# Attention values as a transposed product, and two modulation sections summed as rows in column tiles

## What was changed

- The value product is turned round: the values are the stationary side, the transposed probabilities move, and the result has head dimension on partitions, two heads in two column tiles of 64. It is written to where the queries were, as the branch product wants it, and the eight groups of transposes go.
- As queries now lie along the free axis, ScalarE scales the probabilities ahead of their transposes; VectorE makes the reciprocal earlier. Rounding and remainder of the outputs (`take_mixed`, `mixed_remainders`) go into the last attention unit, whose code ScalarE has once more, outside the loop; TensorE's loop over the units is written out.
- The column sums of sh2 and sc2 are four matmuls of 512 columns in four column tiles of 32; one copy brings them to `tmp` (the `stage` tile), and four small transfers lay the four rows out as columns. The second sum stands behind two chunks of the branch product.

```diff
-            def reduce_to_columns(acc, b, o):
-
-                for k in range(KC):
-                    mm = nc.tensor.matmul(bank[b][:, o + k:o + k + 1], chunk_cols(acc, k // 4, k % 4), ones[:, 0:1],
+            def reduce_to_lanes(acc):
+
+                for q in range(4):
+                    mm = nc.tensor.matmul(bank[7][q * 32:(q + 1) * 32, :], ones[:, 0:32], acc[:, q * 512:(q + 1) * 512],
                                           start=True, stop=True)
                 mm.then_inc(ada_red, 1)
 
...
-                    pe.wait_ge(exp_ok, a + 1)
+                    pe.wait_ge(prob_ok, a + 1)
                     for kt in range(t + 1):
                         for r in range(GQ):
-                            mm = nc.tensor.transpose(bank[4 + kt][:, r * P:(r + 1) * P],
+                            o = (r % 2 * 2 + r // 2) * P
+                            mm = nc.tensor.transpose(bank[4 + kt][:, o:o + P],
                                                      prob[:, r * SEQ + kt * P:r * SEQ + (kt + 1) * P], ident[:, :])
                     mm.then_inc(pT_bank, 1)
                     chunk(base, unit, k + 3, AW, (2, 3))
                     pe.wait_ge(pT_out, CREDIT + a + 1)
                     pe.wait_ge(o_out, CREDIT + a)
-                    v_cols = bass.ds(u * HD + VA, HD) if swa else slice(VB, VB + HD)
-                    for r in range(GQ):
-                        for kt in range(t + 1):
-                            o = kt * GQ * P + r * P
-                            mm = nc.tensor.matmul(bank[7][:, r * HD:(r + 1) * HD], probT[:, o:o + P],
-                                                  proj[:, kt, v_cols], start=(kt == 0), stop=(kt == t))
+                    v0 = VA + u * HD if swa else VB
+                    v_cols = slice(v0, v0 + HD)
+                    for kt in range(t + 1):
+                        for odd in range(2):
+                            o = kt * GQ * P + odd * 2 * P
+                            mm = nc.tensor.matmul(bank[7][odd * HD:(odd + 1) * HD, 0:2 * P], proj[:, kt, v_cols],
+                                                  probT[:, o:o + 2 * P], start=(kt == 0), stop=(kt == t))
                     mm.then_inc(o_bank, 1)
 
-            def transposes(first, source):
+            def merged_transposed():
 
                 for n in range(8):
-                    if first + n >= 3:
-                        pe.wait_ge(t_out, first + n - 2)
+                    pe.wait_ge(merged, 4 if n < 4 else 8)
+                    if n >= 3:
+                        pe.wait_ge(t_out, 8 + n - 2)
                     for m in range(4):
-                        mm = nc.tensor.transpose(bank[4 + (first + n) % 3][:, m * P:(m + 1) * P], source(n, m),
-                                                 ident[:, :])
+                        mm = nc.tensor.transpose(bank[4 + (8 + n) % 3][:, m * P:(m + 1) * P],
+                                                 chunk_cols(gates[:, n % 2, 0:D], n // 2, m), ident[:, :])
                     mm.then_inc(t_bank, 1)
 
-            def outputs_of(n, m):
-                pair = 4 * (n // 2) + m
-                o = QA + pair * P if pair < 8 else QB + (pair - 8) * P
-                return proj[:, n % 2, o:o + P]
-
-            pe.wait_ge(o_out, CREDIT + ATT_STEPS)
-            transposes(0, outputs_of)
-
-            pe.wait_ge(ada_used, CREDIT + 2 * ADA_SECTION)
-            reduce_to_columns(ada_b, 7, 0)
-            pe.wait_ge(t_out, 8)
+            pe.wait_ge(t_out, 4)
             for nu in range(4):
                 if nu == 2:
+                    pe.wait_ge(t_out, 8)
                     pe.wait_ge(bias_in, 1)
                     nc.tensor.matmul(bank[7][:, 64:64 + NG + NE], ones[:, :], bias_part[:, :], start=True, stop=True
                                      ).then_inc(bias_bank, 1)
                 for k in range(8):
                     chunk(K_BRANCH + 8 * nu, BRANCH0 + nu, k, GW, lhs0=8 * (nu // 2), nk=8)
-
-            def merged_of(n, m):
-                if m == 0:
-                    pe.wait_ge(merged, 4 if n < 4 else 8)
-                return chunk_cols(gates[:, n % 2, 0:D], n // 2, m)
-
-            transposes(8, merged_of)
+                    if nu == 0 and k == 1:
+                        pe.wait_ge(o_out, CREDIT + ATT_STEPS)
+                        pe.wait_ge(ada_used, CREDIT + 2 * ADA_SECTION)
+                        reduce_to_lanes(ada_b)
+
+            merged_transposed()
...
+            def lanes_to_columns(i, col):
+
+                act.wait_ge(lanes_ok, i)
+                for q in range(4):
+                    act.dma_start(cols[:, col, 4 * q:4 * q + 4], tmp[32 * q:32 * q + 1, :].rearrange(
+                        "a (p j) -> a p j", j=4)).then_inc(in_cols, 16)
+
...
+            def take_mixed(n):
+
+                k, o = 4 * (n // 2), (QA, QA + 512, QB, QB + 512)[n // 2]
+                nc.scalar.activation(hT_hi[:, k:k + 4, (n % 2) * P:(n % 2 + 1) * P],
+                                     proj[:, n % 2, o:o + 512].rearrange("p (j s) -> p j s", j=4), ACT.Copy
+                                     ).then_inc(t_hi, 1)
+
...
+                    if last and s:
+                        act.wait_ge(split_used, CREDIT + K_BRANCH - KC + 4 * s)
+                        if s == 2:
+                            act.wait_ge(o_out, CREDIT + ATT_STEPS - 2)
+                        for n in (2 * s - 2, 2 * s - 1):
+                            take_mixed(n)
...
+                    act.wait_ge(sum_ok, a + 1)
+                    for r in range(GQ):
+                        p = prob[:, r * SEQ:r * SEQ + nk]
+                        ins = nc.scalar.activation(p, p, ACT.Copy, scale=sm[:, 6, r:r + 1])
+                    ins.then_inc(prob_ok, 1)
...
             for i in range(4 * 8):
+                if i == 10:
+                    act.wait_ge(t_out, 8)
+                    for t in range(NT):
+                        act.dma_start(x1[:, t, :], x_v[:, t, :]).then_inc(in_x1, 16)
                 round_dense(K_BRANCH, LEAD + i)
-            take_transposes(8)
+                if i == 3:
+                    lanes_to_columns(2, C_A2)
+                if i == 2:
+                    act.wait_ge(o_out, CREDIT + ATT_STEPS)
+                    for n in (6, 7):
+                        take_mixed(n)
+            take_merged()
...
-                    v_.tensor_copy(cols[:, C_S2, :], bank[7][:, 0:KC]).then_inc(ada_done, 1)
+                    v_.tensor_copy(tmp, bank[7][:, :]).then_inc(lanes_ok, 1)
...
+            def mixed_remainders(n0, n1):
+
+                for n in range(n0, n1):
+                    ve.wait_ge(t_hi, n + 1)
+                    k, o = 4 * (n // 2), (QA, QA + 512, QB, QB + 512)[n // 2]
+                    part_ = (slice(None), slice(k, k + 4), slice((n % 2) * P, (n % 2 + 1) * P))
+                    v_.tensor_tensor(hT_lo[part_], proj[:, n % 2, o:o + 512].rearrange("p (j s) -> p j s", j=4),
+                                     hT_hi[part_].bitcast(F32), ALU.subtract).then_inc(t_out, 1)
...
+                if u == 0:
+                    ve.wait_ge(in_cols, 64)
...
-                    remainder_att(4 * s + LEAD + 1)
-                    sum_half(base + 4 * s + 1)
-                    remainder_att(4 * s + LEAD + 2)
                     ve.wait_ge(exp_ok, a + 1)
                     if swa:
                         add(v_.tensor_tensor(sm[:, 5, :], sm[:, 2, :], sm[:, 4, :], ALU.add))
                         wait()
-                    add(v_.reciprocal(sm[:, 6, :], sm[:, 5 if swa else 2, :]))
+                    v_.reciprocal(sm[:, 6, :], sm[:, 5 if swa else 2, :]).then_inc(sum_ok, 1)
+                    remainder_att(4 * s + LEAD + 1)
+                    if u == N_UNITS_GATE - 1 and s:
+                        mixed_remainders(2 * s - 2, 2 * s)
+                    sum_half(base + 4 * s + 1)
+                    remainder_att(4 * s + LEAD + 2)
                     remainder_att(4 * s + LEAD + 3)
 
-                    wait()
                     ve.wait_ge(o_bank, a + 1)
-                    v_.tensor_tensor(heads_of(s), bank[7][:, 0:GQ * HD].rearrange("p (h d) -> p h d", d=HD),
-                                     sm[:, 6, :].unsqueeze(2).broadcast_to([P, GQ, HD]), ALU.mult).then_inc(o_out, 1)
+                    o = (QA if s < 2 else QB) + u * GQ * HD
+                    v_.tensor_copy(proj[:, t, o:o + GQ * HD], bank[7][:, 0:2 * P]).then_inc(o_out, 1)
...
-                        ve.wait_ge(ada_done, 2)
+                    if nu == 0 and i == 2:
+                        ve.wait_ge(ada_red, 2)
+                        v_.tensor_copy(tmp, bank[7][:, :]).then_inc(lanes_ok, 1)
+                        mixed_remainders(6, 8)
                     if nu == 0 and i == 5:
+                        ve.wait_ge(in_cols, 128)
+                        v_.scalar_tensor_tensor(out=cols[:, C_A2, :], in0=cols[:, C_A2, :], scalar=1.0,
```

(72 more changed lines are left out.)

## The program it belongs to

```python
mod = silu(c) @ w_ada + b_ada                       # six sections of 2048: sh1, sc1, gt1, sh2, sc2, gt2
h = rms_norm(x, ln1_g) * (1 + sc1) + sh1
proj = h @ w_in                                     # queries, keys, values, indexer, gates ga and gb
# both mixers: 16 query heads of 64; per head
s = einsum('qd,kd->qk', q, k) * scale - slope * rel # window of 128, or the 64 keys that the indexer picks
m = max(s)                                          # the window mixer has a sink logit as well
e = exp(s - m)
p = e / (sum(e) + exp(sink - m))                    # the second mixer: plain softmax
o = einsum('qk,kd->qd', p, v)
merged = sigmoid(ga) * (oa @ w_branch_a) + sigmoid(gb) * (ob @ w_branch_b)
x = x + gt1 * (merged @ w_out)
h = rms_norm(x, ln2_g) * (1 + sc2) + sh2
x = x + gt2 * hier_moe(h, ...)                      # 32 experts of 2048 x 512, weights 403 MB
```

## The kernel as it stood

| | |
|---|---|
| measured, median of 3 | 1713.94 us |
| profiled execution, its own time | 1715.51 us |
| its span in the trace | 1713.8 us |
| TensorE busy | 1395.1 us (81%) |
| VectorE busy | 656.6 us (38%) |
| ScalarE busy | 367.1 us (21%) |
| moved by DMA | 609.14 MB, mean 355 GB/s |
| granted TensorE clock, whole span | 0.925 |

### One profiled run, no edit

How to read it: one execution, slowest core, us unless ns; L and a number is a source line. 1 busy time by engine, 2 the same in 40 slices (tenths; PEclk the granted TensorE clock), 3 DMA queues, 4 the chain that set the end, 5 groups by cost and what they waited for, 6 DMA issues and landing times.

```text
span 1713.8 us, 18657 instructions
## 1 busy us (share of the span) xinstructions
PE 1395.1 (81%) x7208; PEld 785.6 (46%) x7208; DVE 656.6 (38%) x962; ACT 367.1 (21%) x659; POOL 35.5 (2%) x72
## 2 busy tenths in 40 slices
PE   4998899999999989978767767777777677677766
PEld 2567799899998867752212212212122122122111
DVE  3336897878886888850001001111010010011101
ACT  2223455455554333320100100100001001001000
POOL 1001000200000000000000000000000000000000
PEclk8999999999998989988989989889888998898999
DMA  9996995567667968968999999999999999999998
GB/s 356 394 361 238 348 316 214 181 213 245 222 227 253 335 238 307 339 269 369 425 424 425 423 426 423 425 425 424 420 425 426 424 426 424 426 425 422 425 413 316
DMA packets 133811, 609.14 MB, mean 355 GB/s; under 512 B 17512, under 2 KB 17512, under 8 KB 86124
## 3 DMA queue, kind: packets, MB, share of 16 engines
q1 hardware_dynamic: 126280, 603.66, 88.7%
q10 hardware_dynamic: 7464, 4.56, 0.9%
HBM read 606.08 MB, written 2.10 MB: 355 GB/s over the span
## 4 chain that ended last, share of the span: by engine, by line
PE 47%; DMA 32%; DVE 3%; ACT 2%; SPq 2%; issue 2%; ACTq 0%; POOL 0%; DVEq 0%
DMA arena<-in_w_gate_up 19%; DMA arena<-in_w_up 11%; PE bank L942 8%; PE bank L601 8%; PE bank L603 7%; PE bank L602 7%; PE bank L973 4%; PE bank L894 3%; PE bank L991 3%; DMA arena<-in_w_down 2%; SPq L445 2%; ACT arena L1321 1%; PE bank L639 1%; PE bank L788 1%; PE bank L586 1%
## 5 line engine op out<-in xcount | busy, mean ns | idle before, releaser
L942 PE MATMUL bank<-arena 128*32 128x512 f32 x2048 | 396.7, 707 | 172.5 <-DMA arena<-in_w_gate_up 91.7
L942 PEld LDWEIGHTS bank<-arena 128*32 128x32 f32 x2048 | 86.7, 125 | 473.2 <-DMA arena<-in_w_gate_up 167.7
L601 PE MATMUL bank<-w_hi,hT_hi 128*128 128x512 f32 (+2 forms) x768 | 286.3, 373 | 8.2 <-DVE kT L1750 2.8
L602 PE MATMUL bank<-w_hi,hT_lo 128*128 128x512 f32 (+2 forms) x768 | 278.0, 362 | 0.0
L603 PE MATMUL bank<-w_lo,hT_hi 128*128 128x512 f32 (+2 forms) x768 | 278.0, 362 | 0.0
L1081 ACT ACTIVATE w_hi<-arena 128x1024 fp32r<-128x1024 f32 (+2 forms) x192 | 180.1, 947 | 244.0 <-PE bank L603 240.1
L1374 DVE TENSOR_TENSOR w_lo<-arena,w_hi 128x1024 fp32r<-128x1024 f32 (+2 forms) x192 | 207.7, 1082 | 62.6 <-ACT w_hi L1081 61.7
L973 PE MATMUL bank<-arena 128*32 128x512 f32 x896 | 147.1, 700 | 44.1 <-DMA arena<-in_w_down 38.0
L1386 DVE SCALAR_TENSOR_TENSOR arena<-arena,cond 128x1024 f32<-128x1024 f32 x128 | 163.7, 1279 | 14.2 <-DMA arena<-in_w_ada 13.9
L601 PEld LDWEIGHTS bank<-w_hi,hT_hi 128*128 128x128 f32 x768 | 146.5, 191 | 29.9 <-issue 8.2
L602 PEld LDWEIGHTS bank<-w_hi,hT_lo 128*128 128x128 f32 x768 | 146.8, 191 | 13.1 <-issue 0.2
(11 more groups left out here) (206 smaller groups left out, 1002.6 us busy)
## 6 DMA issues: line engine op xcount, KB each, us to landing
arena<-in_w_gate_up SPq DMA_DIRECT2D x128, 1024.0 KB, 19.7
arena<-in_w_up SPq DMA_DIRECT2D x128, 1024.0 KB, 21.3
arena<-in_w_down SPq DMA_DIRECT2D x128, 1024.0 KB, 19.4
arena<-in_w_ada SPq DMA_DIRECT2D x128, 512.0 KB, 5.8
arena<-in_w_in SPq DMA_DIRECT2D x48, 768.0 KB, 5.9
arena<-in_w_ada SPq DMA_DIRECT2D x32, 1024.0 KB, 9.7
arena<-in_w_in SPq DMA_DIRECT2D x24, 752.0 KB, 6.3
arena<-in_w_out SPq DMA_DIRECT2D x16, 1024.0 KB, 7.7
```

The source lines that it names most:

```text
L601: nc.tensor.matmul(out, hi, w_hi[:, s, cols_], start=start, stop=False)
L602: nc.tensor.matmul(out, lo, w_hi[:, s, cols_], start=False, stop=False)
L942: mm = nc.tensor.matmul(bank[b][e * CAP:(e + 1) * CAP, :], hG[:, 4 * c_ + j, o:o + CAP], piece_slot[s % ROWS][:, e, j * FE:(j + 1) * FE], ...
```

## Timing with the edit

New time over old: 0.985, so faster.

The changed kernel takes 1687.61 us, the median of 4 runs (1685.82 to 1693.05), against 1713.49 us before on the same chip: 25.9 us less, ratio 0.985 with a 95% interval of 0.9831 to 0.9869. The profiled execution is the slowest of the four, 5.4 us above their median: 1693.05 us, its span 1691.3 us, 22.5 us shorter than the span before.

What follows compares the result with a forecast made beforehand. TensorE was taken to set the pace up to the expert stage, which weight transfers bind. Terms 12 + 4 + 6 + 8 - 6 = 24 us less gave 1690 us, between 1680 and 1702 us.

Steps and rivals of the forecast that it cites:

- TensorE sets the pace ahead of the experts, so savings are kept: Up to the weight-bound expert stage, which starts when TensorE is through: microseconds saved ahead should reach the end nearly whole.
- The sums, 12 us of row and 4 us of clock: Two column sums of 32 records: 5.9 us saved each, 12 together, plus 2 us of lost clock back at each.
- The estimate of 1.4 us for a set: Column sums: four 512-column matmuls in four column tiles should take 5.46 / 4 = 1.4 us, as in the expert stage.
- The moved copies would cost something: VectorE: small transfers and the moved copies may together cost 1 us.
- The value product, 8 us less on TensorE: Attention steps: 2.00 to 1.2 us with two key tiles, 0.84 to 0.6 with one, eight steps each; 8 us saved.
- The scaling would cost 5 us: Attention steps, between exponentials and transposes: added reciprocal and four ScalarE passes bring waits averaging 0.3 us, 5 us in all.
- The feared way to a slower kernel: Reciprocal behind VectorE's weight work, scaling 2 us late in 16 steps: 32 us, about 1718 us; slower given 0.03.
- The transposes, 6 us: Between the last value product's end and the second sum: transposes and their copies go, saving 6 us.

## Review

### Why the prediction was right, and where its parts were not

Predicted were 1690 us (1680 to 1702), measured 1687.6 us (1685.82 to 1693.05): 26 us less than before, of which the prediction's sum had 24. The main cause is the column sums of two modulation sections. Their 16 matmuls of one column each became four matmuls of 512 columns in four column tiles. Added to the kernel before with the moved copies, the value product as it was, they moved it from 1709.32 to 1693.88 us, 15.4 us; with the narrow matmuls back in the changed kernel they moved it from 1687.61 to 1703.49 us, 15.9 us.

- **TensorE sets the pace ahead of the experts, so savings are kept: right.** The stretch from the first expert matmul to the end is 957.95 us before and 958.52 after.
- **The sums, 12 us of row and 4 us of clock: right, 16 against 15.4 and 15.9.** A row of 32 records took 7.24 and 7.36 us and now takes 1.00 us, 12.6 us less in all; that leaves 2.8 and 3.3 us for the clock. The estimate of 1.4 us for a set was a little high: it was taken from expert matmuls, 5.46 us for four sets, in which the granted clock averaged 0.69, while the new sums run at 1.00. Behind the narrow row the granted clock was 0.52 for 4.7 us and 0.50 for 5.4 us, which is the lower level, 1.2 of 2.4 GHz; after the change it is 1.00 in both places. TensorE had been busy, by its records, for all of the 7.30 us in which the clock began to fall (0.84 on average) and for the 13 us ahead of them, at 1.00, so idle time wasn't the reason. With the narrow matmuls put back into the changed kernel the clock of 0.50 was there again. The Trainium skill (TensorE: Matmul & The Clock Gate, "What's actually happening") says that the gate follows how busy TensorE has been recently; by that sentence alone the clock should have held here. The trace does not agree: 32 records without a gap, of one column each, did not hold it up (the ends of matmul records are modelled, so how busy the array itself was is not seen).
- **The moved copies would cost something: wrong.** The failed step is "small transfers and the moved copies on VectorE may cost 1 us". Two VectorE operations that now run within a unit's loop had kept TensorE's first query transposes waiting for 6.0 us. With them moved alone the kernel before took 1709.32 us in place of 1713.37, 4.0 us less (interval 2.2 to 6.5). The wait stood in the trace of the kernel before at a place, ahead of 200 us, that the prediction hadn't looked at.
- **The value product, 8 us less on TensorE: right as a term.** In the chain of waits 2.00 us became 1.08 with two key tiles and 0.84 became 0.58 with one, so 8 x 0.92 + 8 x 0.26 = 9.4 us; TensorE's whole busy time in the sixteen steps falls by 8.3 us when nothing holds it up (185.55 to 177.22 us, with the scaling left out). The Trainium skill (TensorEngine Tiling (Array Packing), "When to Use Tiling") names this case, a moving side of 64 columns, as one for swapping the sides and two column tiles. Its table under "Theoretical Speedup" gives up to 2x for a small dimension of 64; the trace shows 1.85x with two key tiles and 1.45x with one.
- **The scaling would cost 5 us: mis-sized.** It cost 6.5 us, as with it left out the sixteen steps took 180.02 us in place of 186.51 and the kernel 1683.38 us, 4.2 us less. With 1.8 us of other waits that stand with or without it, nothing was left of the 8.3 us: the sixteen steps take 186.57 us before and 186.51 after, 6.0 us less busy time and 6.0 us more gaps, 4.3 of them in nine waits for ScalarE's scaling. The prediction's two terms, 8 less and 5 more, left 3 us there. In a step with two key tiles the first transpose starts 2.21 us after the last exponential in place of 1.95, though VectorE gave its reciprocal 0.4 us after the exponential: four passes of ScalarE, 1.71 us together, fill the time. The feared way to a slower kernel, scaling 2 us late in each step, did not come: the longest wait is 1.0 us.
- **The transposes, 6 us: right at their place, half of it missing again in the next stage.** Between the kernel with row sums and the old product and the changed kernel, the stretch from value product to branch product shrank by 7.05 us and the branch stage grew by 3.4 us. There a 512 KB piece of modulation weights came 11.52 us after its slot was free, VectorE was late at a unit's end, and TensorE waited 1.81 us. All three traced kernels with the turned product show such a wait (1.81, 2.50 and 2.53 us), the one with row sums and the old product has 0.29 us; two of the three then lose clock over the next unit (0.93). The change also moves the 2 MB load of `x` from ahead of the branch product into it, 20.9 us ahead of the wait: the likely cause, which no run isolated. The prediction had no term for transfers that move.
- **Sum of the parts.** Predicted: 16 for the sums, 6 + 8 - 5 = 9 for turning the product, -1 for the rest. Measured: 15.4, 6.3 and +4.0. The total was closer than its terms, because one term that was too high (the turned product, by 2.7 us) met one with the wrong sign (the moved copies, by 5 us): that they met is luck. The 6.3 us are a difference of two medians of four executions that overlap, so the 2.7 us are not clear of the spread; the sign of the moved copies is.

### What to carry to other kernels

Look for rows of matmuls that are one column wide: 32 such records cost 7.3 us and half of the clock for 5 us more, and the same sum as wide rows in column tiles costs 1.0 us even if its result must then be laid out by small transfers (2.4 to 3.0 us each from issue to landing for the first four here, 3.6 us the median of all eight, with three steps of VectorE's loop to hide them). A softmax scale that moves from behind the value product to ahead of the transposes moves onto the path exponential, reciprocal, scale, transpose: compare its whole duration, not its overlap, with the slack there before turning a product round. Look through the waits of every stage that the diff touches: two lines that seem only moved had 6 us of TensorE's time behind them. And look where a large load moves when the buffer that it lands in comes free at another time.

### What the runs showed of the hardware

The granted clock fell while TensorE was without a gap, in one-column matmuls with a full weight load each: 0.84 over the first row of 7.30 us and 0.68 over the second of 7.38 us, then 0.50 to 0.52 for about 5 us of wide matmuls, and 1.00 after that. It happened at the same two places with the narrow rows put back into the changed kernel (0.86 over the first row and 0.67 over the second, 0.50 behind both), and not at all with the wide ones, in the changed kernel or in the kernel before with row sums alone.
